# Eight PSUM-to-SBUF copies per tile of an RWKV-7 strand moved from ScalarE to VectorE

## The edit

ScalarE's copies of Y (five per tile, 128 x 512 elements), U (128 x 256), GT (64 x 512), Wv (128 x 256) and y (128 x 256) are taken out of its stream and put into VectorE's, at the places where VectorE's stream already waits for the same levels or holds an empty step. The order of steps and their costs stay as they were. TensorE loses one wait (for `prod_r`) and the semaphore `y0_r` goes.

```diff
-    CHAINED = 29
+    CHAINED = 30
...
-            for k in range(3):
+            for k in range(3 + 2 * (levels - 1) + 2 + 2 * NC + 1):
                 yield
-            for j in range(1, levels):
-                act.wait_ge(Y_p, at(Y_p, j))
-                act.activation(Y[:, :, :], hw(bk[2]), ACT.Copy).then_inc(Y_r, 1)
-                yield
-                yield
-            act.wait_ge(U_p, at(U_p, 1))
-            act.activation(U[:, :, :], hv(bk[1]), ACT.Copy).then_inc(U_r, 1)
-            act.wait_ge(W_p, at(W_p, 1))
-            act.activation(GT[:, :, :], hw(bk[3], HD), ACT.Copy).then_inc(W_r, 1)
-            yield
-            act.wait_ge(W_p, at(W_p, 2))
-            act.activation(Wv[:, :, :], hv(bk[2]), ACT.Copy).then_inc(W_r, 1)
-            yield
-            for k in range(2 * NC):
-                yield
-            act.wait_ge(S_p, at(S_p, NC))
-            act.activation(y[:, :, :], hv(bk[0]), ACT.Copy).then_inc(y0_r, 1)
-            yield
             yield
...
                 pe.wait_ge(Y_r, at(Y_r, j))
-                if j == 1:
-                    pe.wait_ge(prod_r, at(prod_r, 2))
...
                 dve.wait_ge(Y_p, at(Y_p, j))
+                dve.tensor_copy(Y[:, :, :], hw(bk[2])).then_inc(Y_r, 1)
                 if j < levels - 1:
...
-            yield
+            dve.wait_ge(U_p, at(U_p, 1))
+            dve.tensor_copy(U[:, :, :], hv(bk[1])).then_inc(U_r, 1)
+            dve.wait_ge(W_p, at(W_p, 1))
+            dve.tensor_copy(GT[:, :, :], hw(bk[3], HD)).then_inc(W_r, 1)
+            yield
+            dve.wait_ge(W_p, at(W_p, 2))
+            dve.tensor_copy(Wv[:, :, :], hv(bk[2])).then_inc(W_r, 1)
             chain(dve.tensor_tensor(tt[:, :], x[:, 0:CW], ck[:, :], ALU.mult))
...
             dve.wait_ge(y_p, at(y_p, 1))
-            dve.wait_ge(y0_r, at(y0_r, 1))
+            chain(dve.tensor_copy(y[:, :, :], hv(bk[0])))
             chain(dve.tensor_tensor(y[:, :, :], hv(bk[2]), y[:, :, :], ALU.add))
```

More of the change, by code:

```diff
@@ L1642, in rwkv_strand @@
         "ss", "norm", "tilde", "tilde_T_psum", "tilde_T", "product", "product_out"))
-    (Mn_r, Y_p, Y_r, X_p, X_r, U_p, U_r, W_p, W_r, sa_p, sa_r, S_p, S_r, y_p, y0_r, var_r, std_r, y_r, chain_s, S_turned, S_nat, S_stored) = (st.sem(n) for n in (
-        "level_mask", "Y_psum", "Y_ready", "X_psum", "X_ready", "U_psum", "U_ready", "W_psum", "W_ready", "sa_psum", "sa_ready", "S_psum", "S_ready", "y_psum", "y_copied", "var", "std", "rw_y_ready", "rw_dve_chain",
+    (Mn_r, Y_p, Y_r, X_p, X_r, U_p, U_r, W_p, W_r, sa_p, sa_r, S_p, S_r, y_p, var_r, std_r, y_r, chain_s, S_turned, S_nat, S_stored) = (st.sem(n) for n in (
+        "level_mask", "Y_psum", "Y_ready", "X_psum", "X_ready", "U_psum", "U_ready", "W_psum", "W_ready", "sa_psum", "sa_ready", "S_psum", "S_ready", "y_psum", "var", "std", "rw_y_ready", "rw_dve_chain",
         "S_turned", "S_natural", "S_stored"))
```

## What the kernel has to compute

```python
def rwkv7_scan(r, decay, k, v, a, b, S0):
    def step(S, inp):
        rt, dt, kt, vt, at, bt = inp
        sa = jnp.einsum('bhvk,bhk->bhv', S, at)
        S = S * dt[:, :, None, :] + sa[..., None] * bt[:, :, None, :] + vt[..., None] * kt[:, :, None, :]
        return S, jnp.einsum('bhvk,bhk->bhv', S, rt)
...
    yc, S = rwkv7_scan(rh, dh, kh, vh, -kk, kk * ah, f32(S0))
    mu = jnp.mean(yc, axis=-1, keepdims=True)
    var = jnp.mean(jnp.square(yc - mu), axis=-1, keepdims=True)
    yc = (yc - mu) * lax.rsqrt(var + RWKV_LN_EPS)
    yc = yc * p['rwkv_ln_w'][l].reshape(C_HEADS, HEAD_DIM) + p['rwkv_ln_b'][l].reshape(C_HEADS, HEAD_DIM)
    yc = yc + jnp.sum(rh * kh * p['rwkv_r_k'][l], axis=-1, keepdims=True) * vh
```

## Baseline

| what | value |
|---|---|
| time, median of 3 runs | 7776.8 us (7768.03 to 7795.43) |
| time of the profiled execution | 7768.03 us |
| span of the profiled execution | 7766.2 us |
| TensorE matmul busy | 6172.4 us (79%) |
| VectorE (DVE) busy | 3125.3 us (40%) |
| ScalarE (ACT) busy | 1292.2 us (17%) |
| mean granted TensorE clock | 0.803 |

### Profiler output for the unedited kernel

One profiled execution on the slowest core, in us unless ns is written; L12 is line 12 of the kernel. 1 busy time (PEld: TensorE's weight loads), 2 busy tenths in 40 slices (PEclk: granted clock), 3 DMA queues, 4 the chain that ended last, 5 costly groups with the idle time before them and its releaser, 6 DMA issues. The chain is left out here.

```text
span 7766.2 us, 64852 instructions
## 1 busy us (share of the span) xinstructions
PE 6172.4 (79%) x23434; PEld 3836.9 (49%) x23434; DVE 3125.3 (40%) x6898; ACT 1292.2 (17%) x2448; POOL 735.1 (9%) x776
## 2 busy tenths in 40 slices
PE   7979445558887599999989794365599866999998
PEld 4534333446686345554455343244467854455543
DVE  2246334885452023330032453358944511333300
ACT  2200212212401011110022002121133011111100
POOL 2300000000034400000032000000000353000000
PEclk9989556556767899999989895565578578999999
DMA  4222111000022421112132220110000223311122
GB/s 140 74 73 76 37 26 45 29 13 11 13 59 66 141 106 54 51 51 65 56 112 81 74 72 25 32 40 29 13 18 6 59 83 132 109 51 51 48 72 94
DMA packets 358059, 462.90 MB, mean 60 GB/s; under 512 B 70258, under 2 KB 261172, under 8 KB 357332
## 3 DMA queue, kind: packets, MB, share of 16 engines
q1 hardware_dynamic: 320932, 358.82, 14.3%
q0 software_dynamic: 36864, 100.71, 4.3%
HBM read 347.87 MB, written 121.69 MB: 60 GB/s over the span
## 5 line engine op out<-in xcount | busy, mean ns | idle before, releaser
L395 PE MATMUL pp<-w_in,nT 128*128 128x512 f32 x2016 | 947.0, 618 | 0.0
L2821 PE MATMUL pg<-nT,wgu 128*128 128x512 f32 (+1 forms) x2112 | 709.6, 489 | 15.9 <-DMA wgu<-in_w_up 15.9
L2821 PE MATMUL pu<-nT,wgu 128*128 128x512 f32 (+1 forms) x2112 | 704.4, 487 | 0.0
L2892 PE MATMUL pm<-w_down,hT 128*128 128x512 f32 x1584 | 683.7, 595 | 24.7 <-DMA hT<-scratch_hT 24.7
L2415 POOL DMA_INDIRECT k_sel<-in_cache_k,kv_idx x256 | 243.9, 953 | 3976.8 <-DVE kv_idx L2548 3753.8
L395 PEld LDWEIGHTS pp<-w_in,nT 128*128 128x128 f32 x2016 | 391.2, 199 | 451.0 <-issue 450.3
L2821 PEld LDWEIGHTS pg<-nT,wgu 128*128 128x128 f32 x2112 | 351.9, 192 | 356.2 <-issue 356.2
L2821 PEld LDWEIGHTS pu<-nT,wgu 128*128 128x128 f32 x2112 | 350.1, 191 | 336.4 <-issue 336.4
L2892 PEld LDWEIGHTS pm<-w_down,hT 128*128 128x128 f32 x1584 | 302.5, 191 | 404.5 <-issue 404.5
L2201 DVE TENSOR_SCALAR_CACHE_REDUCE area<-score,cand 128x384 f32<-128x384 f32 x372 | 350.9, 943 | 10.5 <-PE bank L1764 1.0
L2845 DVE RECIPROCAL exp_neg<-sig 128x512 f32<-128x512 f32 x132 | 337.0, 2553 | 4.5
(11 more groups left out here) (581 smaller groups left out, 9083.9 us busy)
## 6 DMA issues: line engine op xcount, KB each, us to landing
w_in<-in_w_in SPq DMA_DIRECT2D x14, 2048.0 KB, 9.3
scratch_hT<-hT SPq DMA_DIRECT2D x44, 576.0 KB, 2.8
hT<-scratch_hT SPq DMA_DIRECT2D x18, 1408.0 KB, 7.4
wgu<-in_w_gate SPq DMA_DIRECT2D x44, 512.0 KB, 3.9
wgu<-in_w_up SPq DMA_DIRECT2D x44, 512.0 KB, 5.2
w_down<-in_w_down SPq DMA_DIRECT2D x22, 1024.0 KB
x_all<-scratch_x SPq DMA_DIRECT2D x27, 512.0 KB, 15.2
a_tile<-scratch_pa SPq DMA_DIRECT2D x18, 516.0 KB, 3.6
```

Source lines behind the costliest of these rows:

```text
L395: ins = pe.matmul(pp[u % 2][:, 0:cw], nT[:, k, t * P:(t + 1) * P], w[:, k, 0:cw], start=(k == 0), stop=(k == KT - 1))
L2821: ins = pe.matmul(bank[:, 0:cw], wb[b][:, which, k, :], nT[:, k, c0:c0 + cw], start=(k == 0), stop=(k == KT - 1))
L2892: ins = pe.matmul(pm[b][n][:, :], h[b][:, k, :], w[:, k, n * 512:(n + 1) * 512], start=(k == 0), stop=(k == FT - 1))
```

## Measured

Change in run time: +0.94%.

The changed kernel takes 7838.9 us (median of 6 runs, 7829.0 to 7849.9); the kernel before, run beside it, 7766.1 us. The ratio is 1.0094, with a 95% interval of 1.0074 to 1.0115: slower by about 73 us. The profiled executions span 7837.1 and 7766.2 us. The change moves nine copies per tile (five of Y, and one each of U, GT, Wv and y), not the eight of the title.

The account below looks back on a forecast made before the run. The prediction took VectorE to bound the counting and TensorE the attention. Its terms, 19 + 3 + 3 + 5 = 30 us per layer, 60 us for both, gave about 7837 us; it predicted 7835 us, range 7802 to 7866 us.

Parts of the forecast that it names:

- That the change loads the engine that limits the counting: Counting of scores: VectorE, busy 88 to 89 us in every 100, sets the time, so copies added there lengthen it.
- 19 us per layer for the copies there: Counting: about 3.5 of 8 tiles fall into it, at 5.3 us of added VectorE copies per tile, all on the path.
- 3 us for growing waits: Counting: TensorE starts X only once VectorE, behind its counts, has copied Y; 3 us per layer, a guess.
- 5.4 us for XT: Counting: VectorE's own wait for XT, 5.4 us, given as showing its waits can absorb little of the copies.
- 3 us for the first tile: Indexer's scores: the first tile's moved copies cost perhaps 3 us per layer.
- 5 us per layer in the attention: Attention: masking of scores 0.7 us later, TensorE already waiting 15.8 us for it, against 2.7 us for Y; a guess.
- The way to no change: Attention: copies fill VectorE's waits, freed ScalarE feeds it earlier, giving back some 30 us per layer; about 7775 us, chance 0.07.

## Afterwards

### Why the prediction was right, and which of its steps failed

The forecast was about 7835 us, slower, with 7802 to 7866 us as range; 7838.9 us was measured. The direction held and the total came out close, but part of that is luck. The forecast added 60 us to a starting time of 7776.8 us; measured were 73 us on 7766.1 us, so a loss 13 us too small met a start 11 us too high. Within the loss one term was four times too small and others too large.

The 73 us have two causes. 34 us are VectorE's own time while it counts scores, which the moved copies lengthen. 42 us are the attention, where TensorE does the same matmuls at a lower granted clock; what made the clock fall is settled only in part. The indexer's scores gave back 4 us.

**That the change loads the engine that limits the counting: right.** VectorE is busy in the counting for 342 of 382 to 387 us before the change; 31 copies of 0.42 to 0.69 us raised that by 16.7 and 17.0 us in the two layers, and the stretch grew by 15.0 and 19.4 us. With the copies moved only in the three tiles that run wholly beside the counting, it still took 399.2 us in both layers.

**19 us per layer for the copies there, and 3 us for growing waits: somewhat too much.** The measured growth is 17.2 us on the mean of the layers. VectorE's waits did not grow (31 and 26 us before, 29 and 28 us after). They were hardly filled either, as the prediction expected, although it had counted only one of them, 5.4 us for XT. Multiplications of the same sizes that nobody waits for cost 10.1 us per layer in this stretch, the moved copies of the same three tiles 15.1 us. With one profile each, and layers of one kernel that differ by up to 6 us here, this does not show that a copy costs more than VectorE's bare time.

**3 us for the first tile: no such cost.** Beside the indexer's scores the stretch got 1.5 and 2.2 us shorter. VectorE was busy 4.4 us longer there, but its waits for others shrank from 48 and 49 us to 42 and 43 us and took that in. Kernels that left the first tile's copies on ScalarE took 118.9 to 123.3 us there, and the changed kernel 118.1 and 119.3 us, so the gain is hardly clear of the scatter.

**5 us per layer in the attention: the step that failed.** It was reasoned as waiting time of TensorE for later score maxima, added to TensorE work of unchanged length. The stretch lost 13.1 and 29.3 us, 42 us in both layers and more than half of the whole loss. The waits for the maxima did grow, but by 1.1 and 4.0 us only, and TensorE's idle time hardly: by its records 31.5 and 28.6 us before, 30.6 and 30.7 us after. It worked more slowly: for the same matmuls 376.6 and 366.7 us busy before, 390.6 and 393.8 us after, at a mean granted clock of 0.74 and 0.77 before and 0.71 after. The way to no change that the prediction named, an attention that gives back some 30 us per layer because ScalarE is freed, did not come about in either layer.

That the lower clock accounts for the lost time can be worked out: length times mean granted clock (taken from the trace to three places) is the time that the stretch would need at full clock.

| kernel | attention, us | mean clock | product, us |
|---|---|---|---|
| before | 408.1, 395.2 | 0.743, 0.768 | 303.3, 303.4 |
| changed | 421.2, 424.5 | 0.715, 0.709 | 301.1, 301.0 |
| moved beside the counting only | 408.9, 408.9 | 0.739, 0.739 | 302.3, 302.3 |
| moved beside the attention only | 430.9, 433.1 | 0.698, 0.701 | 300.8, 303.5 |
| only Y moved | 414.7, 423.8 | 0.726, 0.709 | 301.2, 300.6 |
| only U, GT, Wv, y moved | 431.2, 431.2 | 0.694, 0.694 | 299.2, 299.2 |
| added work beside the counting | 404.6, 399.0 | 0.749, 0.765 | 303.2, 305.3 |
| added work beside the attention | 412.4, 412.3 | 0.735, 0.735 | 303.2, 303.2 |

Lengths differ by up to 10% and the products by about 2%; where a stretch is longer, it is at half clock for longer. By this measure the slower attentions needed no more full-clock time for the same work. The loss is also beyond the scatter: the eight attentions without moved copies took 395.2 to 412.4 us, the eight with them 414.7 to 433.1 us.

The Trainium skill ("Perfetto Trace Analysis", section "Identifying the Most-Contended Engine") says that the busy share of matmuls is no good measure of how near TensorE is to its limit. The trace agrees, here through the clock: 366.7 and 393.8 us of busy time are the same matmuls.

**Why the clock was lower is settled only in part.** Moving the copies beside the attention alone costs a ratio of 1.0058, while multiplications of nearly equal length on VectorE, with the copies left on ScalarE, cost 1.0026 (1.0011 to 1.0041); the slowest of ten runs with the multiplications (7794.5 us) is faster than the fastest of ten with the copies (7800.0 us). So it is more than VectorE's time. What is left is that TensorE's operands come from a stream which also holds the score maxima, or that ScalarE's stream is freed; these two were not told apart. One new wait, 2.05 us for the score maximum behind the copies of U, GT and Wv, stood where the clock then fell, and looked like the cause. But with the multiplications, which do not bring that wait, the clock fell in the same tile too, a few us later. With only Y moved that wait was gone and the attention still took 414.7 and 423.8 us. With only the others moved it was there, at 431.2 us. The halves together cost hardly more than either alone (1.0094 against 1.0079 and 1.0066), so what lowers the clock is no sum of single copies. The cause of the lower clock stays open.

The two layers of the kernel before differ by 13 us in this stretch with identical instructions. Its windows at the start of the attention show how the clock parts them: two windows of the first layer, then one of the second (PE, PEld, DVE, ACT, POOL busy, granted clock).

```profile
1800.00:1810.00 10.00, 10.00 (x47) 7.87 (x45) 2.86 (x13) 2.94 (x11) 0.00 (x0) 0.50 0.00 0
1810.00:1820.00 10.00, 10.00 (x48) 6.95 (x48) 2.93 (x12) 2.08 (x9) 0.00 (x0) 0.50 0.01 2
...
5656.30:5666.30 10.00, 10.00 (x91) 7.46 (x91) 4.52 (x19) 3.48 (x16) 0.00 (x0) 1.00 0.01 2
```

At the same distance from the start of the stretch the changed kernel shows, in its first and its second layer:

```profile
1811.20:1821.20 10.00, 10.00 (x45) 7.95 (x44) 4.33 (x18) 2.61 (x12) 0.00 (x0) 0.50 0.00 0
...
5699.00:5709.00 10.00, 10.00 (x45) 7.97 (x44) 4.32 (x18) 2.59 (x12) 0.00 (x0) 0.50 0.00 0
```

TensorE's records show no idle time in any of these windows, and it does 45 to 48 matmuls per 10 us at half clock, 91 at full clock. Part of the 29.3 us that the second layer lost is thus that the kernel before went through this part of its attention at full clock there, and the changed kernel did so in neither layer.

### What to carry to other kernels

Where two strands share the engines' streams, read the price of moved work per stretch: in the one that VectorE fills, each copy of 0.7 us costs nearly 0.7 us, however idle VectorE is over the whole kernel (40% busy). In a stretch that TensorE fills, a change on the engines that feed it can cost more through the granted clock than through any wait in the list (here 42 us, against 5 us of longer waits for the maxima), so compare length times clock before looking for a wait to blame. And split a result by stretch before trusting a sum that came out right: here an attention term too small by 16 us per layer was partly hidden by other terms that were too large.

### What was not expected of the hardware

- TensorE stayed at half its clock (0.50, of the two levels, 1.2 and 2.4 GHz, the lower) while its records showed it busy without a gap: 10.00 of 10 us in each of the windows from 1,800 to 1,820 us. The Trainium skill ("TensorE: Matmul & The Clock Gate", section "What's actually happening") says that the throttled state is the default and that activity releases it. The trace agrees on the two levels, but this activity did not release it, and the same instructions of the next layer ran at 1.00.
- The same matmuls took from 395.2 to 433.1 us in this stretch over the profiled executions, at mean clocks from 0.768 down to 0.694. The times of whole runs go with the clock too: with only U, GT, Wv and y moved, ten runs spread over 57 us, the shortest spanning 7787.1 us at a mean clock of 0.804 and the longest 7843.8 us at 0.795. The kernel before spread nearly as far, over 29 runs, from 7740.4 us at 0.808 to 7793.3 us at 0.800. So a difference of some 10 us between two stretches that were profiled once each can be such spread.
